# Making the adaLN gate rows at other points of a diffusion backbone kernel, with a broadcast stationary operand

**Profiler page.** One profiled execution on the slowest core, in us unless ns is written; L12 is line 12 of the kernel. 1 busy time (PEld: TensorE's weight loads), 2 busy tenths in 40 slices (PEclk: granted clock), 3 DMA queues, 4 the chain that ended last, 5 costly groups with the idle time before them and its releaser, 6 DMA issues.

```text
span 1833.1 us, 31860 instructions; the slowest of 8 cores (1818.8 to 1833.1 us)
## 1 busy us (share of the span) xinstructions
PE 1543.9 (84%) x13148; PEld 1242.1 (68%) x13148; DVE 1003.5 (55%) x2588; ACT 368.3 (20%) x991; POOL 426.1 (23%) x380
## 2 busy tenths in 40 slices
PE   4886848887775899999999999999878967838896
PEld 1843538884752899999999999999666644313332
DVE  1845285553498666666666666653268442463333
ACT  2522342220531111111111111111153112200000
POOL 0700002220611022222222222221043021035551
PEclk8886679999895699999999999999988976959998
DMA  9657040001555499999999999999542303539993
GB/s 284 199 181 229 1 138 4 4 14 71 188 181 198 149 324 318 324 319 326 325 324 324 324 321 326 315 333 324 189 162 92 138 1 137 185 105 324 317 317 134
DMA packets 58913, 388.01 MB, mean 212 GB/s; under 512 B 8445, under 2 KB 9214, under 8 KB 43794
## 3 DMA queue, kind: packets, MB, share of 16 engines
q1 hardware_dynamic: 20018, 244.15, 38.6%
q0 software_dynamic: 38752, 141.83, 24.7%
HBM read 385.38 MB, written 0.57 MB: 211 GB/s over the span
## 4 chain that ended last, share of the span: by engine, by line
PE 63%; DVE 16%; DMA 13%; ACT 3%; issue 3%; POOL 1%; SPq 0%; DVEq 0%; ACTq 0%; POOLq 0%
PE psum L1013 16%; PE psum L1024 15%; DMA ring<-in_u_rows,shared 7%; PE psum L834 6%; DMA ring<-in_stream 4%; PE psum L666 3%; PE psum L990 3%; DMA arena<-in_v_rows,shared 2%; PE psum L674 2%; PE psum L1142 2%; PE psum L1213 2%; PE psum L1270 2%; PE psum L623 1%; DVE arena L1858 1%; PE psum L635 1%
## 5 line engine op out<-in xcount | busy, mean ns | idle before, releaser
L1013 PE MATMUL psum<-hT,ring 128*128 128x176 f32 x2048 | 355.9, 318 | 1.2 <-DMA ring<-in_stream 0.6
L1024 PE MATMUL psum<-shared,ring 128*128 128x176 f32 x2048 | 336.7, 314 | 0.5 <-DVE shared L1797 0.5
L1013 PEld LDWEIGHTS psum<-hT,ring 128*128 128x128 f32 x2048 | 314.3, 192 | 1.9 <-DMA ring<-in_stream 1.2
L1024 PEld LDWEIGHTS psum<-shared,ring 128*128 128x128 f32 x2048 | 311.5, 190 | 0.8 <-DVE shared L1797 0.8
L1761 DVE TENSOR_REDUCE arena<-psum 128x128 f32<-128x384 f32 x154 | 85.9, 558 | 186.5 <-PE psum L990 186.5
L556 POOL DMA_INDIRECT arena<-in_u_rows,shared x80 | 76.1, 951 | 349.6 <-DVE arena L1769 348.6
L834 PE MATMUL psum<-arena 64*64 64x64 f32 x3200 | 111.8, 221 | 31.8 <-DVE stat L1522 24.1
L834 PEld LDWEIGHTS psum<-arena 64*64 64x64 f32 x3200 | 106.4, 137 | 35.4 <-DVE stat L1522 24.2
L1971 DVE SCALAR_TENSOR_TENSOR arena<-ring,psum 128x1024 f32<-128x1024 f32 x52 | 63.5, 1221 | 111.3 <-DMA ring<-in_u_rows,shared 106.3
L2275 ACT ACTIVATE shared<-psum 128x176 f32<-128x176 f32 x128 | 40.7, 318 | 399.3 <-PE psum L1013 399.3
L556 POOL DMA_INDIRECT arena<-in_v_rows,shared x80 | 75.1, 939 | 167.0 <-DVE shared L1777 140.4
(11 more groups left out here) (413 smaller groups left out, 2185.6 us busy)
## 6 DMA issues: line engine op xcount, KB each, us to landing
ring<-in_stream SPq DMA_DIRECT2D x114, 2048.0 KB, 12.5
ring<-in_dft SPq DMA_DIRECT2D x1, 2048.0 KB, 7.8
arena<-in_u_rows,shared POOLq DMA_INDIRECT x80, 13.1
arena<-in_v_rows,shared POOLq DMA_INDIRECT x80, 13.7
arena<-in_filter POOLq DMA_DIRECT2D x1, 1216.0 KB, 8.4
x<-in_x SPq DMA_DIRECT2D x1, 1024.0 KB, 21.1
arena<-in_window POOLq DMA_DIRECT2D x1, 1024.0 KB, 18.2
ring<-in_u_rows,shared POOLq DMA_INDIRECT x52, 14.8
```

The lines of the kernel that those rows point to most:

```text
L1013: ins = mm(psum[:, HBANK[n % 2], 0:DENSE], u[:, k * P:(k + 1) * P], hT[:, k, 0:DENSE], start=k == 0, stop=k == KD - 1)
L1024: ins = mm(psum[:, c // 2, DENSE * (c % 2):DENSE * (c % 2 + 1)], v[:, c * P:(c + 1) * P], gw[:, n % 2, :], start=n == 0 and c % 2 == 0, st ...
```

**Starting point.**

| | us |
|---|---|
| three runs | 1844.82, 1839.91, 1972.68 |
| median | 1844.82 |
| the profiled execution's own time | 1834.88 |
| its span in the profile, slowest core | 1833.1 |

**Task.**

```
mp = split(silu(c) @ w_mod[li] + b_mod[li], 6)
x  = x + mp[2] * mixer(modulate(rmsnorm(x), mp[0], mp[1]))
x  = x + mp[5] * peer_ffn(modulate(rmsnorm(x), mp[3], mp[4]))
```

**Change tried.** The spread copy on VectorE and its semaphore go. TensorE reads one column of `modc` as a 128x128 stationary operand through a broadcast view, after a wait for ScalarE's copies of the modulation columns. The four calls move, on TensorE and ScalarE alike:

- `gate0`: to just after the second state output, ahead of the bonus coefficients
- `gate0b`: to between the last of the first 22 weight groups and the first of the 128 steps; the banks 0 and 1 that it uses must be free again before that step
- `gate1`: to ahead of the convolution's last product, behind the products `xmine`
- `gate1b`: to ahead of the loop over gathered rows, behind `sel1`

`STAGES` follows. A ring slot that the `gate1` products gave back is now given back by the first product of `out1`.

```diff
             def gate_rows(stage):
-                pe.wait_ge(s("gate_cols"), GATE_NO[stage] + 1)
+                l, part, made = GATES[stage]
+                for mod in made:
+                    for n in range(MODS[mod][2]):
+                        copied(pe, mod, column_group(mod, n))
                 for h in range(2):
                     g = GROUPS[stage][h]
                     b = bank_free(pe, stage, g)
                     for k in range(4):
-                        ins = mm(b[:, k * P:(k + 1) * P], gate_bc[:, 4 * h + k, :], ident[:], start=True, stop=True)
+                        j = 8 * part + 4 * h + k
+                        ins = mm(b[:, k * P:(k + 1) * P], modc[:, l, j:j + 1].to_broadcast([P, P]), ident[:],
+                                 start=True, stop=True)
                     full(ins, g)
...
-            def gate_columns(stage, l, part):
-                tell(dve, V.tensor_copy(gate_bc[:], bc(modc[:, l, 8 * part:8 * part + 8], P)),
-                     "gate_cols", GATE_NO[stage] + 1)
...
             state_out("state_out1", 1, 5)
+            gate_rows("gate0")
             b = bank_free(pe, "coef", 6)
...
                 first_group(g, back=g == 0)
+            gate_rows("gate0b")
             for g in range(4):
                 bank_free(pe, "hot0", g)
...
+            gate_rows("gate1")
             pe.wait_ge(s("spectra_ready"), 2)
...
             full(ins, 5)
-            gate_rows("gate1", True)
             pe.wait_ge(s("conv_out"), 1)
...
+            gate_rows("gate1b")
             for g in (0, 1):
                 bank_free(pe, "gather", g)
...
-            gate_columns("gate1", 1, 2)
             add_out("gate1", [("out1", 2, 0, 0), ("out1", 3, 0, 1)], MINE, "x_new", 3)
```

More of the change, by code:

```diff
@@ L137 @@
           ("filt", (4, 5, 6, 7, 12, 13, 14, 15), 1), ("norm_f", (4, 5), 1), ("x0", (0,), 1),
-          ("filtF", 8, 1), ("zT", 4, 1), ("zsel", (4,), 1), ("zF", 8, 1), ("conv", (5,), 1),
[1 row of a table removed]
[2 rows of a table added]
           ("norm1b", (4,), 1), ("tokens", (6, 7), 1), ("wk1", (0, 1, 8, 9), 1), ("q1T", (6, 7, 14, 15), 1),
           ("keys1", (2, 3, 4, 5), 1), ("mod1f", (0, 1, 6, 7), 1), ("sel1", (6,), 1),
[1 row of a table removed]
[1 row of a table added]
 def row_group(stage, n):
@@ L187 @@
 NORM_NO = {"norm0": 0, "norm0b": 1, "norm1": 2, "norm1b": 3}
-GATE_NO = {"gate0": 0, "gate0b": 1, "gate1": 2, "gate1b": 3}
+GATES = {"gate0": (0, 2, ("mod0a", "mod0b")), "gate0b": (0, 5, ("mod0d",)),
+         "gate1": (1, 2, ("mod1b", "mod1c")), "gate1b": (1, 5, ("mod1f",))}
 N_PARAMS = 9
@@ L684, in out_product, with gate_rows @@
                         token_product("out0", TILES * j + t, w, 512, t, back=j == 1 and t == 0)
-            def gate_rows(stage, back):
-                pe.wait_ge(s("gate_cols"), GATE_NO[stage] + 1)
+            def gate_rows(stage):
+                l, part, made = GATES[stage]
+                for mod in made:
+                    for n in range(MODS[mod][2]):
+                        copied(pe, mod, column_group(mod, n))
                 for h in range(2):
@@ L692, in gate_rows @@
                     for k in range(4):
-                        ins = mm(b[:, k * P:(k + 1) * P], gate_bc[:, 4 * h + k, :], ident[:], start=True, stop=True)
-                        if back and (h, k) == (0, 0):
-                            hand_back(ins)
+                        j = 8 * part + 4 * h + k
+                        ins = mm(b[:, k * P:(k + 1) * P], modc[:, l, j:j + 1].to_broadcast([P, P]), ident[:],
+                                 start=True, stop=True)
                     full(ins, g)
@@ L929, in _ @@
                 full(ins, NCH + c)
-            gate_rows("gate0", False)
             for g in range(NCH, 2 * NCH):
@@ L1068, in _ @@
                 full(ins, 6 + h)
-            gate_rows("gate0b", False)
             for n in range(2):
@@ L1184, in _ @@
                     ins = mm(b[0:MINE, :], ymine[:, k, :], w[:, k, :], start=k == 0, stop=k == KD - 1)
-                    if j == 1 and k == 0:
+                    if k == 0:
                         hand_back(ins)
@@ L1276, in _ @@
                         ins.then_inc(s("v_summed"), 1)
-            gate_rows("gate1b", False)
         @block.vector
@@ L1620, in _ @@
             modulated("mod0d")
-            gate_columns("gate0", 0, 2)
             add_out("gate0", [("out0", TILES * j + t, t, j) for j in range(2) for t in range(TILES)], P, "x_new", 1)
@@ L1811, in _ @@
             dve.wait_ge(s("s_dotted"), ITEMS)
-            gate_columns("gate0b", 0, 5)
             add_out("gate0b", [("join0", 4 + 2 * t + h, t, h) for t in range(TILES) for h in range(2)], P, "x_new", 2)
@@ L1979, in _ @@
             modulated("mod1f")
-            gate_columns("gate1b", 1, 5)
             add_out("gate1b", [("gather", 0, 0, 0), ("gather", 1, 0, 1)], MINE, "y_done", 1)
@@ L2213, in _ @@
             state_out("state_out1", 1)
+            gate_rows("gate0")
             root(16, 16)
-            gate_rows("gate0")
             norm("norm0b", 0, 1, "wq")
@@ L2283, in _ @@
             A(stat[:, 60:61], ones[:, 0:1], ACT.Copy).then_inc(s("yT_ready"), 1)
-            gate_rows("gate0b")
             norm("norm1", 1, 0, "in")
@@ L2384, in _ @@
                 A(gelu1[:, t:t + 1], dots[:, t:t + 1], ACT.Gelu_apprx_tanh).then_inc(s("gelu1_done"), 1)
-            gate_rows("gate1b")
     return nc
```

**Outcome.** New time over old: 0.9936, so faster.

Over 18 runs of each, the changed kernel took 1828.67 us in the median (1819.56 at best) and the kernel before 1839.86 us (1829.39 at best). The ratio is 0.9936, with a 95% interval of 0.9913 to 0.9959: about 11.8 us faster (7.5 to 16), clear of noise and far inside 2%. Some executions of either kernel run up to 9% longer, with the cores of one die at a lower granted clock; they count in the medians but not in the ratio.

The account below looks back on a forecast made before the run. The prediction took time as bound by a chain across engines, mostly TensorE, with all four gates on it. It summed 6.7 + 4.8 + 2.8 + 3.2 = 17.5 us off 1844.8, giving about 1827 us, range 1813 to 1841.

Parts of the forecast that it names:

- gate1, forecast 6.7 us: Before layer 1's output product: with the 2.92 us copy and the 16 half-clock products gone, it could start 6.7 us earlier.
- a cold start of the output product: At gate1: the output product may itself start cold and give back 1 to 2 us.
- gate0, forecast 2.8 us: At gate0: copy of 0.70 us and products of 2.05 us leave the chain, hidden by VectorE's wait for constants; 2.8 us off.
- gate0b, forecast 4.8 us: Expert stage's end: adds end 7.1 us earlier; stop before the 128 steps costs 3.8 plus 0.6, some 2 us returned.
- The 0.6 us forecast for ScalarE's copy: Ahead of the 128 steps: ScalarE's copy adds about 0.6 us to the 3.8 us stop of gate0b's products.
- an earlier rise of the clock: At the 128 steps: TensorE's clock rises earlier after gate0b's stop and returns some 2 us of its cost.
- The end, forecast 3.2 us: Between last sum and adds: products and ScalarE's copy leave, new place hidden behind the first gathered rows; 3.2 us off.
- The rival: At the 128 steps: the added stop shifts loads, each step loses 0.2 us, ending near 1853 us; no separate chance given.

**Why it is 11.8 us and not 17.5.**

The main cause of the gain is that work which stood on the chain at three places left it. At the end of the expert stage VectorE's gated adds no longer wait for the row (7.1 us off). In front of layer 1's output product the 2.92 us copy and the products behind it are gone (6.7 us off). At the end of the kernel 16 products and a copy of 0.60 us are gone (3.5 us off). Against that stand 3.9 us more ahead of the 128 steps and products that now meet TensorE at half clock. The forecast of 1827 us and its range of 1813 to 1841 us held: measured were 1828.67 us. That it came within 2 us is in good part luck. It was counted from 1844.8 us, the median of three runs, while the kernel before takes 1839.86 us over 18, and the forecast gain of 17.5 us was half as large again as the 11.8 us measured; the two errors nearly cancel. The runs show where the gain was overrated.

**gate1, forecast 6.7 us, measured 5.0.** The stretch up to the output product shrank by 6.7 us, as forecast. The step that failed is that the prediction named a cold start of the output product, 1 to 2 us, and left it out of its sum. The product got 1.6 us longer in the median of the cores (0.8 us on core 7). The windows of the changed kernel on core 7 (columns: stretch, length, busy us with instructions of PE, PEld, DVE, ACT and POOL, then the granted clock, DMA share and GB/s) show it:

```profile
1486.00:1500.00 14.00, 13.65 (x64) 13.65 (x64) 0.29 (x1) 0.00 (x0) 0.00 (x0) 0.50 0.01 1
...
1502.00:1505.00 3.00, 3.00 (x4) 0.63 (x3) 0.00 (x0) 0.00 (x0) 3.00 (x2) 0.50 0.43 82
1505.00:1517.00 12.00, 12.00 (x29) 3.43 (x27) 1.36 (x2) 0.00 (x0) 4.77 (x2) 1.00 0.74 268
```

and those of the kernel before:

```profile
1507.00:1521.00 14.00, 13.72 (x64) 13.72 (x64) 0.22 (x1) 0.00 (x0) 0.00 (x0) 0.50 0.00 0
...
1525.00:1531.00 6.00, 5.49 (x19) 4.02 (x20) 0.45 (x1) 1.19 (x2) 6.00 (x2) 0.51 0.66 221
1531.00:1544.00 13.00, 12.96 (x31) 3.61 (x29) 1.36 (x2) 0.00 (x0) 0.16 (x1) 1.00 0.54 205
```

Before, the gate's products ran at half clock (1.2 GHz) and the clock rose 1.5 to 1.7 us into the output product on seven cores. With them gone, the output product's own first 3.3 to 5.0 us, by core, run at half clock. With the broadcast operand alone and all gates left in their old places, both stretches together were 30.9 us against 31.1 moved and 36.0 before. So dropping the copy is enough for the whole gain, and the move of gate1 brought nothing on top. The Trainium skill, "TensorE: Matmul & The Clock Gate", section "What's actually happening", says that the gate sets the clock by how busy the engine has been recently. The convolution product ahead of this place was busy for 13.7 of 14 us at a granted clock of 0.50 in both kernels, so here recent busy time alone did not bring full clock, and the measurement decides.

**gate0, forecast 2.8 us, measured under 1.** The copy and the products left the chain, and their new place was hidden, as forecast: VectorE still waited for the loaded constants (0.76 us on core 7, 0.69 before). The output product starts 2.1 and 2.6 us earlier in the two pairs of profiles. The step that failed is that what follows was taken to keep its length. Core 7 is one of those on which the output product began at half clock:

```profile
400.00:411.00 11.00, 5.67 (x128) 5.40 (x124) 9.51 (x18) 0.22 (x1) 0.85 (x2) 0.77 0.10 28
411.80:416.00 4.20, 4.15 (x5) 1.85 (x6) 0.00 (x0) 0.00 (x0) 0.00 (x0) 0.50 0.01 4
```

where before it ran at 1.00 from its first product:

```profile
422.00:431.00 9.00, 8.80 (x32) 5.01 (x33) 0.15 (x1) 1.19 (x2) 0.00 (x0) 1.00 0.01 2
```

In the changed kernel the clock was at half when this product began on four of the eight cores in each of its two profiles. There the product took 28.7 to 29.6 us from first to last start; on the other cores it took 27.1, as before, and the gain stayed. The stretch behind it, up to the expert stage, grew by 1.1 us in the median, and that too goes with the clock. Over all eight profiles of this case and their eight cores, it took 75.7 to 76.5 us (once 77.0) where TensorE was back at full clock at most 21.5 us after the output product's last start, and 76.8 to 77.9 us where it was back later. The move is not what decides this: with the copies gone and all gates in their old places the stretch took 77.1 us as well. Why the clock comes back later there was not tested. Both stretches together took 121.4 and 122.0 us in two profiles before, 121.2 and 121.3 us in two after, and 120.4 to 120.5 us in three runs that moved only other gates: 0.9 us gained on average.

**gate0b, forecast 4.8 us (its terms give 4.7), measured about 4.6.** The adds ended 7.1 us earlier, as forecast. The stop ahead of the 128 steps cost 3.9 us, and the steps took 1.4 us less, which gives 2.5 us net against 2.4 forecast. With gate0b alone put back, stop and gain both vanished. This place was no wait of TensorE's: the products ran there at half clock, 3.76 us, right behind the last weight group. The 0.6 us forecast for ScalarE's copy did not come on top: from the last weight group's last start to the first step it was 0.7 us before and 4.5 us after. Made some 50 us earlier instead, in a wait of TensorE for VectorE of about 15 us, they took 2.03 us at full clock, and the stretch ahead of the steps fell from 32.6 to 28.7 us.

That the steps are shorter behind the stop the prediction put down to an earlier rise of the clock, worth 2 us, and the clock records bear it out for half of the cores. In the three profiles with the stop, 12 of 24 cores were at full clock when the first step began, and there the steps took 681.2 us in the median. On the other 12 the clock rose 3.4 to 4.6 us into the steps, which took 683.2 us. Without the stop it rose 2.9 to 6.0 us into them on all 40 cores of five profiles, at 683.4 us. So the term is 2 us where it comes, and it comes on half of the cores.

**The end, forecast 3.2 us, measured 3.5.** 16 products and ScalarE's copy left the chain; the new place ahead of the gathered rows is hidden, as that stretch took 80.1 us against 80.3 and 81.1 before. With that gate alone put back the tail was 6.6 us again, against 6.5 before.

**The rival,** that the stop would shift loads against the steps and cost each step 0.2 us, did not happen: the steps took 682 us against 683, and the little by which they differ goes with the clock, as just told.

Measured terms, from two profiles of each kernel: 5.0 + 0.3 + 4.6 + 3.5 = 13.4 us, with 0.5 us more ahead of the gathered rows that may be chance; the whole time says 11.8 (7.5 to 16). Of the forecast's excess, 1.7 us lie at gate1 and 2 to 2.5 us at gate0, both for the most part in what TensorE's clock took back behind them; the rest is within the uncertainty of the whole time.

**What to carry to other kernels.**

When work leaves TensorE's chain just ahead of a large product, price what follows at the clock it will find, not at the one it had: one of the four gates gave back 1.6 of 6.7 us that way, and another lost most of 2.8 us. A place is a wait only if the trace shows the engine idle there. The stretch that gate0b moved to was this in the kernel before, TensorE busy for 22.46 of 30 us (75%) at a granted clock of 0.50:

```profile
592.00:622.00 30.00, 22.46 (x535) 20.77 (x536) 25.29 (x92) 6.57 (x25) 4.47 (x5) 0.50 0.72 239
```

The move there cost 3.9 us, while the same work 50 us earlier cost nothing that the profile shows. And separate the two halves of such a change: where a slow copy was the price, dropping the copy in place brought all of it.

**What the runs showed of the hardware.**

- A stationary operand read as one column 128 times costs TensorE no more than a spread copy: on core 7 16 products took 2.00 to 2.05 us, or 3.74 to 3.78 at half clock, with either operand.
- TensorE was granted half clock through a product that kept it busy for 13.7 of 14 us (64 matmuls of 128x52 outputs), in both kernels. In the changed kernel the output product behind it, of 128x512 outputs, was at full clock 3.3 to 5.0 us after its start, by core.
- The same product fell differently against the clock by core and execution: in five profiles with gate0 in its new place, layer 0's output product found half clock on 12 of 40 cores and took 28.7 to 29.6 us there, and 27.1 us on the others.
- The DVE copy of 128x1024 that takes 0.69 us elsewhere took 2.92 us where GpSimd's 2.35 us memset ran beside it (core 7 of the kernel before); no run tested that alone. In the same way VectorE's 128x512 multiplication of one line took 1.75 us beside GpSimd's and 0.68 us once GpSimd was done (core 7 of the changed kernel, at 1472.02 and 1482.05).

```profile
1522.53 2.92 DVE L1336 COPY gate_bc<-modc 128x1024 f32<-128x1024 f32 x1
1522.56 2.35 POOL L584 MEMSET arena<- 128x2704 f32 x1 [20.05 <-DVE arena L1931]
```
